# Loads and splits at the start of a decoder trunk: both token tiles ahead of the first weights, and the gates of the first unit ahead of the next weights

## What was changed

At the start, tile 1 of x is loaded by ScalarE's queue instead of SyncE's, and the post-norm gain row, broadcast to all partitions, is issued before the eleven parameter loads instead of behind them. Both tiles of x are transposed and split before the first quarter of weights is split, and the matmuls of unit 0 go by `k` with both tiles inside, instead of tile 0 over all `k` and then tile 1. In the first phase alone, the gates and products of unit 0 stand ahead of the splits of unit 1's first three quarters on ScalarE and VectorE, and the second load of down weights is issued behind the loads of unit 2.

```diff
@@ -346,8 +345,6 @@
 
             sp.dma_start(xres[:, 0, :], x[0, 0:P, :]).then_inc(x_in[0], 16)
             for q in range(NQ):
-                if q == 2:
-                    sp.dma_start(xres[:, 1, :], x[0, P:2 * P, :]).then_inc(x_in[1], 16)
                 quarter(ffn_w_gate[0, 0], 0, q)
                 quarter(ffn_w_up[0, 0], 1, q)
             for ph, (kind, layer, which) in enumerate(PHASES):
@@ -372,8 +369,9 @@
                     load_unit(1)
                     if ph == 0:
                         load_down(0)
+                    load_unit(2)
+                    if ph == 0:
                         load_down(1)
-                    load_unit(2)
                     load_down(2)
                     for u in range(3, NF):
                         load_down(u)
@@ -444,6 +442,7 @@
             for weight, col in EPS_COL.items():
                 step(pool.memset(col, EPS / weight ** 2))
             assert step.k == CONST_EPS
+            pool.dma_start(gpost[:, :], gain_row(1)).then_inc(gpost_in, 16)
             step(pool.memset(prow[:, 1, :], 0.0))
             rows = "(t c) -> t c"
             for dst, src in (
@@ -459,7 +458,6 @@
                     (lrw[:, :, :], gla_w_in[0].rearrange("(k p) n -> p k n", p=P)[:, :, 3072:3072 + GLA_RANK]),
                     (dtw[:, :, :], ssd_w_in[0].rearrange("(k p) n -> p k n", p=P)[:, :, 6144:6144 + SSD_H])):
                 pool.dma_start(dst, src).then_inc(params_in, 16)
-            pool.dma_start(gpost[:, :], gain_row(1)).then_inc(gpost_in, 16)
             step(pool.memset(tri[:, :], 1.0))
             step(pool.affine_select(out=tri[:, :], in_=tri[:, :], compare_op=ALU.is_ge, fill=0.0, base=0,
                                     pattern=[[1, P]], channel_multiplier=-1))
@@ -616,9 +614,9 @@
                     act.activation(gcol[:, :], ps[:, 3, 0:12 * KD], ACT.Copy).then_inc(gains_done, 1)
                     act.wait_ge(gains_done, 1)
                     x_high(0, 0, range(KD))
+                    x_high(0, 1, range(KD))
                     for q in range(NQ):
                         gate_up_hi(0, q)
-                    x_high(0, 1, range(KD))
                     pre_root(0, 0)
                     pre_root(0, 1)
                     return
@@ -668,10 +666,14 @@
                     hT_high(u + hiddens, 1, par)
                     for q in range(3 if early else 2, NQ):
                         gate_up_hi(unit + 1, q)
+                if ph == 0:
+                    for t in range(NT):
+                        gate(units, t, 0)
                 for q in range(3):
                     gate_up_hi(units + 1, q)
-                for t in range(NT):
-                    gate(units, t, 0)
+                if ph > 0:
+                    for t in range(NT):
+                        gate(units, t, 0)
                 gate_up_hi(units + 1, 3)
                 hi(SLOT_DOWN[0], n0[SLOT_DOWN[0]])
                 for t in range(NT):
@@ -933,6 +935,7 @@
                 pipeline(act, n, body)
 
             act.dma_start(grow, norm_gain.rearrange("l n (k c) -> (l n k) c", c=P)).then_inc(grow_in, 16)
+            act.dma_start(xres[:, 1, :], x[0, P:2 * P, :]).then_inc(x_in[1], 16)
             act.wait_ge(consts, CONST_EPS)
             boundary(0)
             for ph, (kind, layer, which) in enumerate(PHASES):
@@ -1061,9 +1064,9 @@
                 if b == 0:
                     dve.wait_ge(gains_done, 1)
                     x_low(0, 0, range(KD))
+                    x_low(0, 1, range(KD))
                     for q in range(NQ):
                         gate_up_lo(0, q)
-                    x_low(0, 1, range(KD))
                     pre_root(0, 0)
                     pre_root(0, 1)
                     return
@@ -1128,10 +1131,14 @@
                     hT_low(u + hiddens, 1, par)
                     for q in range(3 if early else 2, NQ):
                         gate_up_lo(unit + 1, q)
+                if ph == 0:
+                    for t in range(NT):
+                        hidden(hiddens, t, 0)
                 for q in range(3):
                     gate_up_lo(units + 1, q)
-                for t in range(NT):
-                    hidden(hiddens, t, 0)
+                if ph > 0:
+                    for t in range(NT):
+                        hidden(hiddens, t, 0)
                 gate_up_lo(units + 1, 3)
                 lo(SLOT_DOWN[0], n0[SLOT_DOWN[0]])
                 for t in range(NT):
@@ -1550,7 +1557,8 @@
             def first_pair(ph, between=None):
 
                 units = gate_units_before(ph)
-                for t, k in itertools.product(range(NT), range(KD)):
+                order = [(t, k) for t in range(NT) for k in range(KD)] if ph else [(t, k) for k in range(KD) for t in range(NT)]
+                for t, k in order:
                     if t == 0 and k % 2 == 0:
                         pe.wait_ge(gu_lo, units * 4 + (k // 2 + 1))
                     pe.wait_ge(xT_lo, 16 * ph + 8 * t + k + 1)
@@ -1559,7 +1567,7 @@
                         mm.then_inc(gu_mm, 1)
                     elif t == 1 and k % 2 == 1:
                         mm.then_inc(gu_read, 1)
-                    if (t, k) == (0, KD - 2 if ph else 1):
+                    if ph > 0 and (t, k) == (0, KD - 2):
                         x_transposed(ph, 1)
                     if between is not None and (t, k) == (1, KD // 2 - 1):
                         between()
@@ -1909,8 +1917,9 @@
             warm(5)
             pe.wait_ge(grow_in, 16)
             pe.transpose(ps[:, 3, 0:12 * KD], grow, ident[0:12 * KD, 0:12 * KD]).then_inc(gains_T, 1)
-            x_transposed(0, 0)
-            warm(5)
+            for t in range(NT):
+                x_transposed(0, t)
+                warm(5)
             for ph, (kind, layer, which) in enumerate(PHASES):
                 if kind == "ffn":
                     ffn(ph)
```

More of the change, by code:

```diff
@@ L1 @@
-import itertools
 from contextlib import ExitStack
```

## The computation

```python
def rmsnorm(x, g):
    y = x * lax.rsqrt(jnp.mean(x * x, axis=-1, keepdims=True) + NORM_EPS)
    return y * g

def swiglu(h, w_gate, w_up, w_down):
    return (jax.nn.silu(h @ w_gate) * (h @ w_up)) @ w_down

for i in range(2):
    g = norm_gain[i]
    h = swiglu(rmsnorm(x, g[0]), ffn_w_gate[i, 0], ffn_w_up[i, 0], ffn_w_down[i, 0])
    x = x + 0.5 * rmsnorm(h, g[1])
    h = mixer(rmsnorm(x, g[2]))          # GLA, then SSD
    x = x + rmsnorm(h, g[3])
    h = swiglu(rmsnorm(x, g[4]), ffn_w_gate[i, 1], ffn_w_up[i, 1], ffn_w_down[i, 1])
    x = x + 0.5 * rmsnorm(h, g[5])
```

## Baseline

| | us |
|---|---|
| median of 3 runs | 1129.59 |
| lowest, highest | 1124.82, 1131.05 |
| the profiled execution, its time | 1131.05 |
| the profiled execution, its span | 1129.3 |
| TensorE matmul busy | 1103.1 (98%) |
| VectorE busy | 732.1 (65%) |
| ScalarE busy | 633.3 (56%) |

### Its profile

One profiled execution on the slowest core, in us unless ns is written; L12 is line 12 of the kernel. 1 busy time (PEld: TensorE's weight loads), 2 busy tenths in 40 slices (PEclk: granted clock), 3 DMA queues, 4 the chain that ended last, 5 costly groups with the idle time before them and its releaser, 6 DMA issues. The chain is left out here.

```text
span 1129.3 us, 16283 instructions
## 1 busy us (share of the span) xinstructions
PE 1103.1 (98%) x5825; PEld 940.5 (83%) x5825; DVE 732.1 (65%) x1172; ACT 633.3 (56%) x987; POOL 55.8 (5%) x81
## 2 busy tenths in 40 slices
PE   8999999999899999999999999999999989999997
PEld 6888888899778888888888887989999977888886
DVE  5655555785686555567554556798989978655553
ACT  7544444874575444457444446685777757444443
POOL 3000000000000000000000000241111110000000
PEclk9999999999999999999999999998999989999999
DMA  9855545375257655555755645475555425656530
GB/s 313 279 187 179 190 158 160 106 230 166 95 161 242 212 185 168 167 186 196 232 172 167 219 136 144 135 240 168 169 168 165 149 92 177 234 187 206 168 109 37
DMA packets 162878, 199.26 MB, mean 176 GB/s; under 512 B 6372, under 2 KB 145856, under 8 KB 162832
## 3 DMA queue, kind: packets, MB, share of 16 engines
q1 hardware_dynamic: 160288, 190.86, 51.9%
q0 software_dynamic: 2384, 7.72, 2.0%
q10 hardware_dynamic: 160, 0.08, 0.0%
HBM read 197.56 MB, written 1.08 MB: 176 GB/s over the span
## 5 line engine op out<-in xcount | busy, mean ns | idle before, releaser
L1470 PE MATMUL ps<-ws,xT 128*128 128x512 f32 x2208 | 513.6, 390 | 3.3 <-DVE ws L1042 2.5
L1470 PEld LDWEIGHTS ps<-ws,xT 128*128 128x128 f32 x2208 | 412.1, 188 | 93.0 <-DVE ws L1042 4.9
L1489 PE MATMUL ps<-ws,hT 128*128 128x512 f32 x1344 | 334.5, 399 | 3.9 <-DVE hT L1331 3.9
L1042 DVE TENSOR_TENSOR ws<-raw,ws 128x1024 fp32r<-128x1024 f32 x184 | 223.3, 1223 | 122.9 <-ACT ws L595 122.9
L1489 PEld LDWEIGHTS ps<-ws,hT 128*128 128x128 f32 x1344 | 251.0, 190 | 57.3 <-issue 5.8
L595 ACT ACTIVATE ws<-raw 128x1024 fp32r<-128x1024 f32 x184 | 193.0, 1061 | 152.3 <-PE ps L1470 144.7
L960 DVE TENSOR_TENSOR ws<-raw,ws 128x2048 fp32r<-128x2048 f32 x88 | 202.1, 2297 | 81.5 <-ACT ws L535 81.1
L535 ACT ACTIVATE ws<-raw 128x2048 fp32r<-128x2048 f32 x88 | 167.6, 1914 | 54.6 <-PE ps L1489 54.6
L1524 PE MATMUL ps<-xT,ws 128*128 128x256 f32 x960 | 119.1, 284 | 0.4 <-ACT feat L541 0.4
L1524 PEld LDWEIGHTS ps<-xT,ws 128*128 128x128 f32 x960 | 116.6, 192 | 1.2 <-DVE ws L960 0.6
L1055 DVE TENSOR_TENSOR hT<-ps,hT 128x256 fp32r<-128x256 f32 x88 | 33.6, 420 | 84.6 <-ACT hT L605 84.4
(11 more groups left out here) (217 smaller groups left out, 626.9 us busy)
## 6 DMA issues: line engine op xcount, KB each, us to landing
raw<-in_ffn_w_down SPq DMA_DIRECT2D x88, 512.0 KB, 4.2
raw<-in_ffn_w_gate SPq DMA_DIRECT2D x86, 512.0 KB, 4.0
raw<-in_ffn_w_up SPq DMA_DIRECT2D x86, 512.0 KB, 5.0
raw<-in_ssd_w_in SPq DMA_DIRECT2D x48, 512.0 KB, 4.8
raw<-in_gla_w_in SPq DMA_DIRECT2D x24, 512.0 KB, 4.7
raw<-in_ssd_w_out SPq DMA_DIRECT2D x16, 512.0 KB, 4.3
raw<-in_gla_w_out SPq DMA_DIRECT2D x8, 512.0 KB, 4.7
exps<-cs_rows POOLq DMA_DIRECT2D x8, 512.0 KB, 4.7
```

The source lines that it names most:

```text
L1042: dve.tensor_tensor(ws[:, 0:2, 1, c], raw[:, 0:2, c], ws[:, 0:2, 0, c].bitcast(F32), ALU.subtract).then_inc(gu_lo, 1)
L1470: mm = pe.matmul(ps[:, bank + t, :].rearrange("p (s n) -> p s n", s=2), xT[:, k, a, t * P:(t + 1) * P], ws[:, 0:2, b, k * UW:(k + 1) * UW] ...
L1489: mm = pe.matmul(ps[:, 2 * t + n, :], hT[:, par, j, a, t * P:(t + 1) * P], ws[:, slot, b, off:off + 512], start=(first and j + a + b == 0) ...
```

## Expected

TensorE was taken to bound the first feed-forward phase. Unit 0's 1.1 us loss and about 3.0 us of gate idling put unit 1 4.2 us later; transfers added up to 1 us, giving 1134 us (range 1129.5 to 1138.5).

## Timing with the edit

The kernel now needs 1.2% more time.

The changed kernel takes 1141.39 us (median of 4 runs, 1137.81 to 1144.41); the kernel before, beside it, 1127.2 us. The ratio is 1.0125, with a 95% interval of 1.0098 to 1.0151: slower by about 14 us (11 to 17 by the interval).

A forecast was written before the change was run, and what follows sets the result against it.

The forecast's parts named there:

- TensorE sets the end, and a delay early on reaches it: First feed-forward phase: TensorE runs sweeps back to back from 23.93 us, so unit 1's later start reaches the span's end undiminished.
- Unit 0 ends later although the last quarter of its weights is no longer waited for: Unit 0's matmuls: start near 13.7 us, 48 fill 11.4 us, end near 25.1, a loss of 1.1 us.
- The gates ahead of unit 1's splits leave TensorE idle for 3.0 us: Between units 0 and 1: last gate, high part, low part idle TensorE about 3.0 us; unit 1 begins near 28.1.
- the second down-projection load is queued later: up to 1 us more, partly hidden: First-phase weight loads: later queueing, together with earlier x and gain transfers, adds up to 1 us, partly hidden.
- earlier x and gain transfers in the way of the quarters: At the start: these transfers share DMA engines with weight quarters; with the later down load, up to 1 us more.
- The way to end not slower, the two tiles split some 4 us sooner: At the start: unit 0's matmuls start near 9.5, end near 21, the gate stall fills the gain; 1129.5 us.

## Afterwards

### Why the prediction was wrong: right places, one wait priced too low, the clock left out

The prediction said 1134 us, slower by 0.4%; the kernel takes 1141.39, slower by 1.25%. The main cause of the loss is two changes in the order of work in the first feed-forward phase, each of which makes TensorE, the engine that sets the end there, stand still: the gates of unit 0 (ScalarE's silu) ahead of the splits of unit 1's weights into high and low parts, and the second load of down weights behind the loads of unit 2. With both undone and all the rest of the change kept, the kernel took 1128.6 us, a ratio of 1.0008 to the kernel before (0.9984 to 1.0032). With the gates alone put back it took 1135.48, with the load alone 1135.73: each is worth some 6 us. Part of both costs is a lower clock of TensorE behind the idle times.

- **TensorE sets the end, and a delay early on reaches it: held.** At the start of unit 2's sweep (its 48 gate and up matmuls) the delay is 14.1 us, the difference of the medians 14.2. That the two agree so closely is luck: the interval of the difference is 11 to 17 us, and against 1129.53, the median of 25 later executions of the kernel before, it is 11.9. In the two profiled executions the delay is still 14.1 us at 307 us and 7.6 at the end, since that of the kernel before ran at a lower clock in three places late on where the other did not.
- **Unit 0 ends later although the last quarter of its weights is no longer waited for: held, but too small.** Its first matmul was put near 13.7 us and came at 13.69. The 48 matmuls were counted at 0.237 us each, 11.4 us in all; they took 12.70, since TensorE had stood idle for 2.66 us and ran from 13.7 to 16.5 us at a granted clock of 0.50. The loss is 2.4 us, not 1.1.
- **The gates ahead of unit 1's splits leave TensorE idle for 3.0 us: held, again too small.** TensorE waited 3.59 us. The table load of ScalarE for the silu (1.28 us), which the sum had left out, now starts at 25.80, when tile 0's matmuls end, so that the gates end at 27.9, 1.5 us behind unit 0 instead of the 0.42 counted; no run takes this load away, so its share is read from the timeline alone. Page "ScalarE: Activation LUTs" of the Trainium skill, section "What ACT_TABLE_LOAD costs", gives about 1283 ns for such a load; the trace agrees, with 1.28 us, but shows none of the 1380 ns of drain that the section adds to a switch: the first gate starts at 27.09, where the load ends. Unit 1 begins at 30.19 instead of the 28.1 predicted, and its first 24 matmuls take 7.35 us instead of 5.74, at a lower clock again.
- **The step that failed: "the second down-projection load is queued later: up to 1 us more, partly hidden".** It is a whole second idle time, 4.3 us, and 1.6 us of slower matmuls behind it. With the load alone moved back in the kernel before, with nothing else changed, the kernel is 0.69% slower (1137.22 against 1129.53 us). The mechanism is a list worked in order. The loads of unit 2 wait for the low parts of unit 1, whose buffers they fill (the first left at 31.30 us); the down load needs no such wait, but stands behind them. So it left at 34.5 us instead of by 19.8, after some 5 us in which the transfers moved nothing, and shared the DMA engines with unit 2's weights. ScalarE waited 4.6 us for it, and the gates of unit 1 stand behind that split in its list; TensorE waited for the product. Page "DMA: Bandwidth & Descriptors" of the Trainium skill, section "Anatomy of one DMA — SWDGE (gpsimd) path", says in an account of DMAs issued by GpSimd that a semaphore wait is spent on the issuing sequencer before dispatch, and the DMA engines only consume their queues. For these loads, issued by SyncE, the trace agrees: 0 GB/s from about 26.4 to 31.2 us, with the load still to be issued. The other half of the term, earlier x and gain transfers in the way of the quarters, cost nothing that shows: TensorE was busy through all 12.70 us of unit 0.
- **The clock was left out altogether.** Every idle time was priced at its own length. With the idle times filled by matmuls of zeros the granted clock stayed at 1.00 in the three stretches behind them, which took 4.7 us less, and the kernel took 1136.43 us, 5.0 less: about a third of the loss is not waiting but slower matmuls after it. Page "TensorE: Matmul & The Clock Gate" of the Trainium skill, section "What's actually happening", has the throttled level as the default that activity releases; the three stretches at 0.50 behind idle times, and 1.00 in their place with the idle times filled, agree.
- **The way to end not slower, the two tiles split some 4 us sooner: did not come.** Tile 1 can only follow tile 0 on the same engines, and its last low part ended at 12.08 us, near the 12.4 counted; with the start alone changed unit 2's sweep still begins 2.5 us later than before.

In the terms of the sum: unit 0 2.4 us (1.1 predicted), the hand-over to unit 1 3.8 (3.0) and 1.6 of slow matmuls behind it, the late load 4.4 and 1.6 behind it (up to 1 us, partly hidden, was predicted); that is 13.8 of the 14.1 us; the transposes at the lower clock make the rest (0.88 us instead of 0.60).

### What to carry to other kernels

Where a queue is worked in order, ask of every transfer what it stands behind, not only what it waits for itself: a load that is free to go loses its lead behind one that waits for a buffer. Price a split that several engines need in turn (here high part, gates, product, transposes) by the whole chain behind it in each engine's list. And to an idle time of a matmul engine that is otherwise always busy, add what the traces of the kernel show of its clock behind such idle times (here 1.5 to 1.6 us each).

### What was not expected of the hardware

Behind idle times of 2.66, 3.59 and 4.29 us the granted clock of TensorE fell from 1.00 to 0.50 (2.4 to 1.2 GHz) in part of what followed, which cost 1.5, 1.6 and 1.6 us against the same matmuls at the full clock, in the run with these idle times filled. In two of the three places the fall came only after the work had begun again: between 30.1 and 32.0 us the mean was still 0.64, from 32 to 34 us it was 0.50, and in the third place 0.73 from 50.4 to 52.0 and 0.50 from 52.0 to 53.5, so a stretch that begins behind an idle time and starts well can still slow down. Nor does a fall come each time: behind the same wait of 1.93 us, some 310 us into the span, the same 18 matmuls took 5.93 us in the profiled execution of the kernel before and 4.35 in that of the kernel after.
